# Two of the last five weight chunks loaded by two DMAs each, 120 partitions and 8 partitions

**Profiler page.** How to read it: one execution, slowest core, us unless ns; L and a number is a source line. 1 busy time by engine, 2 the same in 40 slices (tenths; PEclk the granted TensorE clock), 3 DMA queues, 4 the chain that set the end, 5 groups by cost and what they waited for, 6 DMA issues and landing times.

```text
span 600.3 us, 6427 instructions; the slowest of 8 cores (595.2 to 600.3 us)
## 1 busy us (share of the span) xinstructions
PE 503.1 (84%) x2344; PEld 369.7 (62%) x2344; DVE 478.4 (80%) x576; ACT 429.6 (72%) x569; POOL 0.4 (0%) x5
## 2 busy tenths in 40 slices
PE   5999799889899938888888888888999997777773
PEld 5999677679886625555555565565556554455441
DVE  4785677666579977988889889888699988778786
ACT  4654789945498867777877877878698976566572
POOL 0000000000000000000000000000000000000000
PEclk9999989989899987999999999999899999987998
DMA  8999969530979999999999999999999999999960
GB/s 246 322 324 338 338 229 287 162 133 19 317 239 324 343 346 343 342 325 319 348 344 346 342 335 328 339 346 339 345 343 328 336 342 338 335 346 340 334 220 35
DMA packets 28550, 180.18 MB, mean 300 GB/s; under 512 B 3172, under 2 KB 3172, under 8 KB 7912
## 3 DMA queue, kind: packets, MB, share of 16 engines
q1 hardware_dynamic: 28520, 179.78, 89.4%
HBM read 179.25 MB, written 0.52 MB: 299 GB/s over the span
## 4 chain that ended last, share of the span: by engine, by line
PE 35%; DVE 29%; DMA 18%; ACT 14%; issue 4%; SPq 0%; ACTq 0%; DVEq 0%
DVE parts L649 24%; DMA spare<-w_down 11%; PE bank L973 9%; PE bank L958 8%; ACT parts L353 8%; PE bank L959 6%; DMA raw<-w_down 5%; PE bank L1196 2%; PE bank L949 1%; PE bank L951 1%; PE bank L950 1%; ACT rows L454 1%; DVE hid_t L912 1%; DVE small L858 1%; DVE z L856 1%
## 5 line engine op out<-in xcount | busy, mean ns | idle before, releaser
L649 DVE TENSOR_TENSOR parts<-raw,parts 128x1024 fp32r<-128x1024 f32 (+1 forms) x213 | 244.2, 1191 | 58.7 <-ACT parts L353 58.3
L353 ACT ACTIVATE parts<-raw 128x1024 fp32r<-128x1024 f32 (+1 forms) x213 | 209.7, 1029 | 54.2 <-DMA raw<-w_down 23.2
L649 DVE TENSOR_TENSOR parts<-spare,parts 128x1024 fp32r<-128x1024 f32 x110 | 129.4, 1218 | 16.7 <-ACT parts L353 16.5
L958 PE MATMUL bank<-parts,hid_t 128*128 128x512 f32 x256 | 116.0, 453 | 24.9 <-DVE parts L649 24.3
L958 PE MATMUL bank<-parts,h_t 128*128 128x512 f32 x256 | 113.2, 442 | 27.9 <-DVE parts L649 24.9
L353 ACT ACTIVATE parts<-spare 128x1024 fp32r<-128x1024 f32 x110 | 111.5, 1051 | 19.0 <-DMA spare<-w_down 10.0
L959 PE MATMUL bank<-parts,hid_t 128*128 128x512 f32 x256 | 104.1, 407 | 0.0
L959 PE MATMUL bank<-parts,h_t 128*128 128x512 f32 x256 | 102.4, 400 | 0.0
L958 PEld LDWEIGHTS bank<-parts,hid_t 128*128 128x128 f32 x256 | 50.3, 196 | 73.0 <-DVE parts L649 58.4
L958 PEld LDWEIGHTS bank<-parts,h_t 128*128 128x128 f32 x256 | 49.0, 191 | 71.6 <-DVE parts L649 55.4
L959 PEld LDWEIGHTS bank<-parts,hid_t 128*128 128x128 f32 x256 | 50.5, 197 | 7.2
(11 more groups left out here) (170 smaller groups left out, 572.2 us busy)
## 6 DMA issues: line engine op xcount, KB each, us to landing
raw<-w_down SPq DMA_DIRECT2D x41, 1024.0 KB, 28.7
raw<-w_up SPq DMA_DIRECT2D x36, 1024.0 KB, 16.0
spare<-w_up SPq DMA_DIRECT2D x28, 1024.0 KB, 17.1
spare<-w_down SPq DMA_DIRECT2D x22, 1024.0 KB, 29.5
raw<-w_o SPq DMA_DIRECT2D x11, 1024.0 KB, 5.6
raw<-w_uq SPq DMA_DIRECT2D x6, 1024.0 KB, 20.5
spare<-w_o SPq DMA_DIRECT2D x5, 1024.0 KB, 9.6
raw<-w_kv SPq DMA_DIRECT2D x16, 288.0 KB, 13.6
```

The lines of the kernel that those rows point to most:

```text
L353: act.activation(hi(u)[:, 0:n_cols], raw_of(n)[:, UNIT * (u % 2):UNIT * (u % 2) + n_cols], ACT.Copy)\
L649: dve.tensor_tensor(lo(u)[:, 0:n_cols], raw_of(n)[:, UNIT * (u % 2):UNIT * (u % 2) + n_cols], hi(u)[:, 0:n_cols].bitcast(f32), ALU.subtrac ...
L958: pe.matmul(bank[:, b, :], left(x[:, k, :, :]), hi(u)[:, cols], start=start and i == 0, stop=False, skip_group_check=True)
```

**Old kernel.**

| what | value |
|---|---|
| time, median of 3 runs | 601.05 us (599.9 to 601.29) |
| time of the profiled execution | 602.25 us |
| its span on the slowest core, core 5 | 600.3 us |
| spans of the other cores | 595.2 to 599.9 us |
| mean granted TensorE clock, core 5 | 0.962 |
| busy share PE / DVE / ACT | 84% / 80% / 72% |
| HBM traffic over the span | 299 GB/s |
| DMA landing of a `w_down` chunk, median from issue | 28.7 us (raw), 29.5 us (spare) |

**Computes.**

```python
def sq_relu_mlp(x, w1, w2):
    return jnp.square(jax.nn.relu(x @ w1)) @ w2        # w2: 8192 x 2048

h = layer_norm(ALPHA * h + y, ln_g[i, 0], ln_b[i, 0])
h = layer_norm(ALPHA * h + sq_relu_mlp(h, mlp_w1[i], mlp_w2[i]), ln_g[i, 1], ln_b[i, 1])
```

**Change tried.** For the two chunks the one DMA of 128 partitions becomes two on the same queue, of partitions 0 to 119 and of partitions 120 to 127. The second has a semaphore of its own, and ScalarE waits for both before it reads the chunk. Bytes, buffers and the order of the chunks stay.

```diff
+RELIEVED, MOST = (N_CHUNKS - 5, N_CHUNKS - 3), 120
...
+        rest_loaded = {n: sem(f"rest_loaded{n}") for n in RELIEVED}
...
+                elif n in RELIEVED:
+                    sp.dma_start(raw_of(n)[0:MOST, :], source(n)[0:MOST, :]).then_inc(loaded, 16)
+                    sp.dma_start(raw_of(n)[MOST:P, :], source(n)[MOST:P, :]).then_inc(rest_loaded[n], 16)
                 elif n < N_CHUNKS - 1:
                     sp.dma_start(raw_of(n), source(n)).then_inc(loaded, 16)
...
                     if u % 2 == 0:
                         act.wait_ge(*landed(n))
+                        if n in RELIEVED:
+                            act.wait_ge(rest_loaded[n], 16)
```

**Estimate beforehand.** The stream of weights, with every chunk waiting for one lagging engine, bounds the kernel's end. Of 1.5 us possible gain 1.2 us was counted: 601.05 - 1.2 = 599.85, called 599.8 us, between 598.5 and 601.5 us.

**After the run.** Change in run time: +1.9%.

The changed kernel takes 612.33 us (median of 4 runs, 608.88 to 617.22) against 601.17 us for the kernel before (4 runs). The ratio is 1.0194, with a 95% interval of 1.0118 to 1.027.

The account below looks back on a forecast made before the run.

Parts of the forecast that it names:

- that the transfer rate stays as it was: In the closing weight stream, all engines keep moving about 340 GB/s together, some 21 GB/s for each of 16.
- another way: The eight partitions go to one engine, which gets 128 KB more; end near 603 us; slower by over 0.3%: chance 0.11.
- That 120 partitions use fifteen engines, and eight spread out: In both split chunks, 128 partitions go eight to an engine, so 120 use only fifteen; the other eight spread out.
- That the engine which is spared is the laggard: At the stream's end one engine lags some 5 us; the change takes 64 KB twice from it, some 6 us.
- That VectorE's rate limits the gain to 1.5 us: From 573.3 us VectorE has twelve units of 1.2 us, then TensorE 1.15 us: end 588.9, 1.5 us earlier than 590.39.

**Why the prediction was wrong.**

The prediction was 599.8 us, 0.2% faster, within 598.5 to 601.5 us. The kernel became 1.9% slower, 612.33 us.

**The step that failed: that the transfer rate stays as it was.** The prediction took 21 GB/s for each engine, 340 GB/s together, from the profile of before, and only moved bytes between engines. In the changed kernel the rate of every core falls to 211 to 248 GB/s from 560 to 580 us (312 to 342 before). The median packet of 8 KB on the slowest core takes 605 ns in place of 309. The cause is the DMA over 120 partitions, which slows the whole stream of the core while DMA engines work on it. With that DMA alone, the other eight partitions left out, the rate was 225 GB/s on the slowest core and the time 1.0146 times that of before (1.0112 to 1.0179). Two DMAs of 64 partitions did the same, 248 GB/s and a ratio of 1.0152 (1.0117 to 1.0186). Two DMAs of 1024 columns over all 128 partitions kept 322 GB/s and a ratio of 0.999 (0.9968 to 1.0011), and the eight-partition load as an extra kept 331 GB/s and 1.0018 (0.9988 to 1.0047). So neither the number of DMAs, nor the added wait, nor the small DMA is to blame. A slower kernel had been given a chance of 0.11, by another way: the eight partitions all on one engine, for a time near 603 us. That way did not come about; the direction was thought of, the cause was not.

**How it can do so much with two chunks.** A DMA engine's share of a whole chunk is 64 KB, eight partitions. The engines do not land their shares together: on core 7, the slowest, the 15 shares of the fifth chunk from the end, the first that was split, landed from 562.97 to 579.38 us. So for some 20 us there is always an engine that works on one of the split chunks, and the others slow down too. The engine that has no part in the DMAs over 120 partitions landed its share of the fourth chunk from the end at 564.22 us and of the second, its next large one, at 569.34: 5.1 us for 64 KB, where 21 GB/s would need 3.1.

That engines collide where they write the partitions fits with a packet time that doubles, from 309 to 605 ns, but it is argued and not shown: no run separates writing the on-chip memory from reading HBM. The Trainium skill, page DMA: Bandwidth & Descriptors, section The descriptor swizzle, says that in a transfer of 128 partitions each engine writes a port of the memory that no other one writes. No run here shows ports; that DMAs over all 128 partitions kept their rate, and those over 120 or 64 did not, agrees with it.

**That 120 partitions use fifteen engines, and eight spread out: right.** The records of the semaphores show 15 landings for the 120 partitions and 8 for the eight. The Trainium skill, page DMA: Bandwidth & Descriptors, section Why a DMA increments its semaphore by 16 and not by 1, says that a DMA uses the largest number of engines up to 16 that divides the outermost dimension of both sides, here the partitions and the rows; the 15 and 8 agree.

**That the engine which is spared is the laggard, the one that all chunks wait for: wrong as well.** These are the times (us) at which the engines' shares of three chunks landed on core 7 of the changed kernel, sorted, from the records of their semaphores; the first entry of the middle line is the count that the issue itself adds for the missing engine:

```
sixth from the end   559.10 559.22 559.32 559.65 560.37 560.44 560.56 561.10 562.66 563.15 564.95 565.46 565.66 565.75 568.28 573.49
fifth (120 rows)     542.09 562.97 563.25 564.38 565.10 565.16 565.34 565.59 567.27 568.02 569.77 570.82 571.26 571.49 573.25 579.38
fourth               564.22 567.38 567.70 569.08 569.88 570.26 570.35 570.75 572.91 573.30 574.61 575.80 575.96 576.46 579.57 583.40
```

The spared engine is the one that lands first in the fourth chunk, at 564.22 us: no other could, 1.25 us after the first share of the fifth, as 64 KB at 21 GB/s take 3.1 us. The last engine landed its share of the sixth chunk at 573.49 us, over 9 us later than that. If an engine works through the queue in order, the spared engine was not the last one, and the laggard kept its 64 KB. On the other seven cores, too, the first share of the fourth chunk landed before the last one of the sixth, by 0.03 us on core 4 and by 4 to 9 us on the rest. The laggard even seems to have got a row more: the last to land of the fifth chunk was one of the eight partitions, at 579.84 us, 0.46 us after the last of the 120, and on all eight cores one of the eight came last. Even at the old rate the change would hardly have reached what it was aimed at.

That there is a laggard could be read from the rate that fades out; which engine it is could not. Nor is there one on every core. Before the change the shares of the sixth chunk landed over 10.2 us on core 5, the last one 3.6 us behind the one before it, but over 3.9 us on core 7.

**That VectorE's rate limits the gain to 1.5 us** was never put to the test, since the chunks came later and not earlier.

**What to carry to other kernels.**

In a stream of DMAs that keeps all DMA engines busy, a tile that has to be split is better split by columns, with all 128 partitions in each DMA: here that cost nothing that could be measured, while two large DMAs over 120 partitions cut the rate of the whole stream by some 30% for 20 us. Before bytes are taken from a slow engine, see from the landing times of the shares whether the engine that will be spared is the slow one; the partition numbers do not tell.

**What the runs showed of the hardware that was not expected.**

A large DMA over 120 or 64 partitions slowed not only itself but the whole queue around it: 211 to 271 GB/s per core against 305 to 342 GB/s, over 560 to 580 us, in all the kernels that have one and in none that has not. Busy shares do not show this, as the DMA stayed at 1.00 through it; the GB/s line does. With 64 + 64 partitions, where all 16 engines take part, the loss is as large as with 120 (1.0152 and 1.0146). A DMA of eight partitions, 64 KB, into another buffer did no measurable harm at the same place in the queue (1.0018, 0.9988 to 1.0047).
